# A hybrid attention layer on 8 cores: attention outputs turned by DMA, a beginning in half ticks, and a second PSUM bank for the queries

**Profiler page.** The page is one execution under the profiler, slowest core; times in us unless marked ns, Lnnn a source line. Parts: engine busy times, 40 slices in busy tenths (PEclk is TensorE's granted clock), DMA queues, the critical chain, the costliest instruction groups (busy, mean ns, idle before and its releaser), DMA issues.

```text
span 2421.7 us, 57715 instructions; the slowest of 8 cores (2410.8 to 2421.7 us)
## 1 busy us (share of the span) xinstructions
PE 2218.5 (92%) x20964; PEld 1683.4 (70%) x20964; DVE 1019.3 (42%) x2275; ACT 1444.1 (60%) x3053; POOL 457.5 (19%) x713
## 2 busy tenths in 40 slices
PE   4698999799999899999999997999998898999999
PEld 3587887655555677666666666888887755776688
DVE  4555555588777640000000014435455466602222
ACT  3353534588887446999999972125445464449800
POOL 0000000067777740000000000000000057600000
PEclk9999999999999999999999999999999999999999
DMA  7553441467666233333333339842212131110066
GB/s 195 143 98 69 86 74 35 144 227 242 237 239 234 52 59 69 71 71 71 70 62 63 71 83 265 266 122 87 71 41 73 62 108 62 63 62 1 9 183 193
DMA packets 77334, 268.34 MB, mean 111 GB/s; under 512 B 8960, under 2 KB 54272, under 8 KB 54400
## 3 DMA queue, kind: packets, MB, share of 16 engines
q0 software_dynamic: 12336, 117.48, 22.1%
q1 hardware_dynamic: 46288, 130.38, 16.3%
q10 hardware_dynamic: 18432, 16.79, 2.0%
HBM read 324.42 MB, written 50.33 MB: 155 GB/s over the span
## 4 chain that ended last, share of the span: by engine, by line
PE 45%; ACT 25%; DMA 12%; issue 10%; DVE 7%; POOL 1%; DVEq 0%; ACTq 0%; SPq 0%; POOLq 0%
ACT PT L703 20%; PE psB L922 19%; PE psA L922 18%; DMA xf<-xall 5%; ACT xb L659 3%; PE psA L897 2%; DVE xb L736 2%; DMA xres<-xloc_p 2%; PE psA L938 2%; DMA xf<-xloc_p 2%; PE psB L929 1%; DMA ws<-w_grp 1%; DMA y<-ysb 1%; PE psA L950 1%; DVE qt L818 1%
## 5 line engine op out<-in xcount | busy, mean ns | idle before, releaser
L703 ACT ACTIVATE PT<-psA,negc 128x1536 bf16<-128x1536 f32 x448 | 619.3, 1513 | 3.1 <-PE psA L962 1.4
L922 PE MATMUL psB<-ws,xnT 128*128 128x256 bf16 x3584 | 435.9, 276 | 35.3 <-DVE VBE L796 32.4
L922 PE MATMUL psA<-ws,xnT 128*128 128x256 bf16 x3584 | 432.1, 274 | 3.3 <-DVE VBE L796 0.8
L975 PEld LDWEIGHTS psB<-VAE,PT 128*128 128x128 bf16 (+1 forms) x5248 | 329.5, 97 | 121.9 <-issue 27.9
L922 PEld LDWEIGHTS psB<-ws,xnT 128*128 128x128 bf16 x3584 | 345.3, 99 | 81.1 <-issue 38.9
L975 PE MATMUL psB<-VAE,PT 128*128 128x129 bf16 (+1 forms) x5248 | 374.7, 220 | 5.9 <-DVE OE L864 5.5
L922 PEld LDWEIGHTS psA<-ws,xnT 128*128 128x128 bf16 x3584 | 344.1, 98 | 50.9 <-issue 10.2
L962 PE MATMUL psA<-QTA,KAT 128*128 128x512 bf16 (+1 forms) x1312 | 359.2, 379 | 6.5 <-ACT PT L703 5.4
L864 DVE COPY OE<-psB 128x516 f32<-128x516 f32 x32 | 22.3, 696 | 676.4 <-PE psB L975 676.4
L676 ACT ACTIVATE junk<-wk 128x128 bf16<-128x128 f32 x612 | 184.0, 301 | 194.7 <-DVE wk L793 186.0
L659 ACT ACTIVATE xb<-xf 128x2048 bf16<-128x2048 f32 x94 | 179.5, 1910 | 158.6 <-PE psA L897 38.4
(11 more groups left out here) (96 smaller groups left out, 2558.4 us busy)
## 6 DMA issues: line engine op xcount, KB each, us to landing
xf<-xall SPq DMA_DIRECT2D x64, 1024.0 KB, 5.5
ws<-wbf POOLq DMA_DIRECT2D x39, 1024.0 KB, 5.2
wbf<-w_grp POOLq DMA_DIRECT2D x32, 1024.0 KB, 8.3
ws<-w_grp POOLq DMA_DIRECT2D x25, 1024.0 KB, 8.3
y<-ysb ACTq DMA_DIRECT2D x128, 128.0 KB, 4.9
xf<-xloc_p SPq DMA_DIRECT2D x14, 1024.0 KB, 6.1
xf<-xloc_s SPq DMA_DIRECT2D x10, 1024.0 KB, 10.3
rope<-rope_p SPq DMA_DIRECT2D x65, 128.0 KB, 5.4
```

Source lines behind the costliest of these rows:

```text
L703: ins = ACTE.activation(out=PT[p][:, 0:512 * n].rearrange("p (a n) -> p a n", a=n), in_=psA[:, 3 * tri:3 * tri + n, :], func=ACT.Exp, bias ...
L922: ins = PE.matmul(proj_bank(pu)[:, 0:n], lhsT=lhs, rhs=w[:, c, :], start=(c == 0), stop=(c == 15))
L975: ins = PE.matmul(pso(j), lhsT=pt[:m, i * 512 + j * 128:i * 512 + (j + 1) * 128], rhs=VAE[:m, vpos(s, c), g, 0:129], start=(s["u"] == 0 an ...
```

**Old kernel.**

- median of 3 runs: 2437.43 us (2432.44 to 2617.44)
- the profiled execution: 2422.75 us
- its span, slowest core: 2421.7 us (cores: 2410.8 to 2421.7)
- busy share of the span: PE 92%, ACT 60%, DVE 42%, POOL 19%
- mean granted TensorE clock: 0.983 of full speed
- DMA: 268 MB, mean 111 GB/s
- first norms and first window round: 0 to 162 us
- window heads, prompt: 162 to 455 us
- K and V, prompt: 455 to 800 us
- queries and gates, prompt: 800 to 935 us
- full attention, prompt: 935 to 1443 us
- output projection, prompt: 1450 to 1575 us
- window heads, sample: 1575 to 1941 us
- K and V, sample: 1941 to 2029 us
- queries and gates, sample: 2029 to 2107 us at the queries' end, attention from there
- full attention, sample: to 2297 us
- output projection, sample: 2305 to 2422 us

**Reference program.**

```python
def encoder_layer(h, norm_w, w_in, q_norm_a, k_norm_a, q_norm_b, k_norm_b, rpb, w_out, rope_tabs):
    u = rms_norm(h, norm_w) @ w_in
    qa, ka, va, za, qb, kb, vb, zb = jnp.split(u, split_points(), axis=-1)
    qa = apply_axial_rope(rms_norm(heads(qa), q_norm_a), rope_tabs)
    ka = apply_axial_rope(rms_norm(heads(ka), k_norm_a), rope_tabs)
    ya = global_gqa(qa, ka, heads(va)) * jax.nn.silu(za)          # 8 heads, 2 K/V heads, all tokens
    yb = neighbourhood_attention(rms_norm(qb), rms_norm(kb), vb, rpb) * jax.nn.silu(zb)   # 8 heads, 8x16 window
    return h + jnp.concatenate([ya, yb], axis=-1) @ w_out
```

**Change tried.** It has four parts.

**Beginning.** The prompt's norms are planned in half ticks, two for a tile, with one projection in each half instead of two in each tick. The scaling (`sc`) of a tile moves from one tick ahead of its transpose to the half tick ahead of it. The V product of the first window round is cast by ACT instead of DVE.

```diff
@@ bproj
-                              "what": ...
+                              "on_act": by_tile and name == "VBE", "what": ...
@@ aattn
             if it["end"]:
                 P.add("aoev", {**it, "pv": P.get("pv"), "e": P.num("oe") % 2}, oev=1, rl=1, og=1)
+                if (it["h"], it["qc"]) != (7, 1):
+                    i = P.num("ot") % 4
+                    P.add("ot", {**it, "og": P.get("og"), "i": i}, **{f"dot{i}": 16})
...
-        for h2 in range(4):
-            o = {"src": "OGA", "h2": h2, "pair": P.num("pair") % 2}
-            P.add("tr", {**o, "og": P.get("og")}, xtr=1)
-            o["xtr"] = P.get("xtr")
-            P.add("trev", {**o, "pv_at": P.get("pv")}, **{f"pr{o['pair']}": 1})
+        o = {"src": "OGA", "pair": P.num("pair") % 2}
+        P.add("tr", {**o, "og": P.get("og")}, xtr=1)
+        o["xtr"] = P.get("xtr")
+        P.add("trev", o, **{f"pr{o['pair']}": 1})
@@ outproj
-        ot = (P.get("pr0"), P.get("pr1"))
+        ot = [(name, P.get(name)) for name in ("dot0", "dot1", "dot2", "dot3", "pr0", "pr1")]
@@ norms
-        if ticks == 1:
-            yield from pipe(items, [(0, load), (3, tr), (3, trev), (2, sc), (1, sq)])
+        if ticks == 2:
+            spread = [it if n == 0 else {} for it in items for n in range(ticks)]
+            yield from pipe(spread, [(6, tr), (6, trev), (5, sc), (3, sq), (0, load)])
@@ the loop over SEQS
-            for i, _ in enumerate(norms(seq)):
-                if i == 6:
+            for i, _ in enumerate(norms(seq, 2)):
+                if i == 12:
                     P.add("rpb", {}, dcr=16)
-                if i == 8:
+                if i == 16:
                     issue()
                     issue()
                     hold[0] = False
-                if i >= 4:
-                    next(gen)
+                if i >= 8:
                     next(gen)
...
         battn(seq, 3, gen, 17, 0)
+        queries = aproj(seq)
+        ticks = seq["nk"] + 8
+        for i in range(17, ticks):
+            next(gen)
+            if i == 19:
+                P.add("qrope", {"tag": seq["tag"]}, gq=1)
+            if i >= ticks - 3:
+                next(queries)
@@ build_program
-        OTA = place("OTA", [128, 8, 1024], BF16, o_r + 43520)
+        OTA = place("OTA", [128, 8, 1024], BF16, o_x)
+        xfs = [place(f"xfs{i}", [128, D], F32, o_r + 21760 + 8192 * i) for i in range(2)]
+        xbs = [place(f"xbs{i}", [128, D], BF16, o_r + 43520 + 4096 * i) for i in range(2)]
...
+        def psT(s):
+            return (psA[:, 4, :] if s["dst"] == "QTA" and s["j"] % 2 == 0 else psB[:, 1, :]).bitcast(BF16)
@@ sync_program
+                elif kind == "ot":
+                    sp.wait_ge("og", s["og"])
+                    SP.dma_start_transpose(out=OTA[:, s["h"], s["qc"] * 512:(s["qc"] + 1) * 512].rearrange("p (j t) -> p j t", j=4),
+                                           in_=OGA[:, s["h"], s["qc"] * 512:(s["qc"] + 1) * 512]).then_inc(sem[f"dot{s['i']}"], 16)
@@ pool_program, wkv
                     po.wait_ge("xtr", at("xtr"))
+                    for i in range(4):
+                        po.wait_ge(f"dot{i}", at(f"dot{i}"))
@@ act_program
+                elif kind == "ev" and s.get("on_act"):
+                    ac.wait_ge("proj", s["proj"])
+                    ac.wait_ge("pv", s["pv_free"])
+                    ACTE.copy(out=VBE[s["hp"] % 2][:, s["slot"], :, 0:128], in_=heads(proj_bank(s["pu"])[:, 0:256])).then_inc(sem[f"ev{s['pu']}"], 1)
@@ dve_program, aoev
-                        z = OGA[:, s["qc"] * 4 + j, s["h"] * 128:(s["h"] + 1) * 128]
+                        z = OGA[:, s["h"], (s["qc"] * 4 + j) * 128:(s["qc"] * 4 + j + 1) * 128]
@@ pe_program
-                    for c in range(16):
+                    for c in range(4 if s["src"] == "OGA" else 16):
...
-                    pe.wait_ge("tcp", at("tcp"))
+                    pe.wait_ge("tcp", s["k"] - 1 if s["dst"] == "QTA" else s["k"])
```

48 lines of the change are left out of this document (27 added, 21 removed).

**Effect.** Faster: a run takes 1.0% less time than it did.

The changed kernel takes 2409.11 us (median of four, 2402.86 to 2415.18) where the kernel before took 2432.44 in the same rounds (median of three, 2432.36 to 2437.43). The ratio is estimated at 0.9897, 95% interval 0.9853 to 0.9942; timed again later, in other rounds, it was 0.9903 (0.9876 to 0.9929). So it is about 1% faster, which counts as "within 2%". The forecast was 2398 us and 39 us of gain; 23 to 26 came.

What follows compares the result with a forecast made beforehand. TensorE was taken as nearly full in the attentions, DMA at 0.88 in the first output projection, leaving room at beginning, seams and query loop. Terms -17 - 11.4 + 3 - 6 - 4.5 - 3 = -38.9 gave 2398 us; range 2370 to 2428.

Steps and rivals of the forecast that it cites:

- Half ticks and V on ScalarE: Beginning, norm ticks: tick falls from 7.40 to 5.52 us, 10.6 us of stall stay; -17 us (bounds -24 to -8).
- no wait for the V bank: Sign that the forecast is right: in the beginning TensorE no longer waits for the V bank (2.74 us before).
- 50 + 13.4 + 2 x 5.5 = 74.4 for the ninth tile's landing: Beginning: weight groups issued at about 50 us take 13.4, two tile loads 5.5 each, so the ninth tile lands at 74.4.
- Queries inside the K/V phase: Seam from K/V to queries: three query projections between the last K transposes save 5.7 us a group, -11.4 together (0 to -13).
- Rope table scaled earlier: K/V loop: scaling moved into a K/V tick delays that tick's load; +3 us (0 to +5).
- Second query bank: Query loop: transposes stop waiting for the previous copy; half the wait taken in each group, -6 us (0 to -13).
- Sample group's end: End of sample attention: 7 us of transposes go, some 2.5 return as slow-clock matmuls; -4.5 us (-3 to -6.5).
- Prompt group's end: End of prompt attention: output projection held by transfers, only DMA idle time near 1443 can be won; -3 us (0 to -6.4).
- the lower half: Prompt group's end: low share of the possible gain taken because the K/V weight load moves about 6 us earlier into residual loads.
- Transposing DMAs: Attention: fifteen of sixteen half heads transposed by DMA, taken as hidden; nearest row 4.9 us, other end 172 us.
- The slow rival: Transposing DMAs late, first output projection waits for all; at 20 us each +83, 2520 us; chance 0.09.
- Transfers hold the beginning and VectorE the query loop: Rival: beginning gains only 8 us, query bank 0, the rest as forecast; -24, 2413 us; chance 0.17.

**Why the prediction was right and wrong.**

The forecast's terms, in its order, against the differences of the table:

- *Half ticks and V on ScalarE*, -17: measured -8.7 to -10.4, with -1.5 behind it that was not foreseen (the cast's place in the projections that follow). The tick was right (5.52 us, as worked out), but the sign "no wait for the V bank" did not come (20.4 us of waits). The stall was mis-sized: 10.6 us was the estimate, but the third tile's transposes at 36.10 and the last at 110.00 leave 73.9 - 55.2 = 18.7 us. The step that failed is "50 + 13.4 + 2 x 5.5 = 74.4 for the ninth tile's landing". The groups were issued at 53.64, took with one tile 19.8 us (18.9 before, as I had it), the second tile took 7.2 instead of 5.5, and from its landing at 80.65 to its transposes 6.9 us went by instead of 4.7, two late tiles standing in a row. Together 3.6 + 0.9 + 1.7 + 2.2 = 8.4 of the 8.5 us between 79.1 and 87.58. That the two groups are half of the stall is shown by moving them (8.9 to 10.6 us); some 9 us stay without them, and their cause is open.
- *Queries inside the K/V phase*, -11.4: measured -6.0 and -5.0 at the seams. Right, and next late there is GpSimd, as said. In the sample group the query loop, with the second bank, is 1.0 us longer and without it 2.2 (129.7 against 127.5), so that much of the seam is paid back.
- *Rope table scaled earlier*, +3: measured +2.3 to +3.6, all of it in the prompt group and none in the sample group's K/V stage. Right in size; the table's 2.5 us of VectorE became 3.5 in the K/V loop.
- *Second query bank*, -6: measured 1.2 us in the sample group and nothing that can be read in the prompt group. Mis-sized, and near its own bound of 0: I took half of a wait as gain, but 2.6 us of the waits went and the time hardly moved, so something else holds the tick. The text says that VectorE's own work is nearly as long as the tick; it is busy 49.7 of the 66 us of the loop in the kernel before, so this is not what the trace shows, and what holds the tick is open. The addition on VectorE has a median of 603 ns (409 to 1386) in the changed kernel's prompt group, against 556. The Trainium skill, "GPSIMD Engine Reference", section "Specifications", says that VectorE contends with GpSimd in instructions with two SBUF inputs, and the 0 worked out from it lay nearer than the -6; the longer addition agrees with it, but no run shows that this is what holds the tick.
- *Sample group's end*, -4.5: measured -5.8 and +2.0 to +3.2, so -2.6 to -3.8. Right, with the start of the projection at the lower clock level (2.1 us of it, by the starts above).
- *Prompt group's end*, -3: measured -6.2 and +5.7 to +8.5, so -0.5 to +2.3. The step that failed was the taking of "the lower half" of a gain: the text named the very collision (the K/V weights moving into the residual loads) and left it without a price. It eats the gain: with the load in its place the projection gives back 6.3 to 9.1 us, with the load moved 2.8, about what the sample group gives back too. That 2.8 is the second thing left out here: the lower clock level at the start was priced in the sample group alone.
- *Transposing DMAs*: landing in 5.4 us (median), not 172; attention stages unchanged, no wait of TensorE for one. The slow rival fell. The Trainium skill, "VectorE: DVE Perf Modes", section "The three transpose paths", gives 1309 ns a block, from which 5.2 us was estimated; the trace agrees (5.4), and nothing here shows the strided case.

By the rivals, the time lies nearest to "Transfers hold the beginning and VectorE the query loop" (2413, measured 2409): bank at 0, beginning near its lower bound. I gave it 0.17 because the ticks of before waited for VectorE and not for loads. Its mechanism is not quite what came: on core 7 six of the ten steps between tiles take 5.5 to 5.9 us, so loads do not hold the loop throughout; one long stall does.

The range (2370 to 2428) held the time, but the gain of 23 to 26 us lies at or below the lower edge of the forecast's own 25 to 48. Three terms missed, all to the same side. Part of the nearness of 2398 to 2409 is luck: 2383.9 was moved up by 14.7 us to a median of 2437.43, and against the 2432.44 of the result above it would have been 9.7, and the forecast 2393.6.

**What to carry to other kernels.**

When a stage is started earlier, list every load whose issue moves with it and price each against the loads that it now meets: a load of 4 MB that nobody needs for 500 us cost 14 us beside the output projection, 7 beside the window weights and nothing behind the first window round. A mean DMA share of 0.85 in a stage does not tell whether transfers hold it: look for the one late transfer and for what was issued beside it, and move that. And before moving work onto another engine to free a busy one, see what stands ahead of it in that engine's order: the same cast brought nothing that can be read in half ticks and made whole ones 13 us longer.

**What the runs showed of the hardware.**

- A transposing DMA of 128 x 512 two-byte elements from on-chip memory to on-chip memory landed in 2.3 to 8.6 us (median 5.4), and put 544 packets on its queue (16,320 for 30). Thirty of them raised the DMA share of the attentions from 0.35 to 0.39 and from 0.07 to 0.14, and lengthened neither.
- One load of K/V weights (2 MB landed, 4 MB read) held residual tiles of 128 KB that were issued beside it: one was awaited for 15.45 us, against 2.42 without it. Moving the load gave 14.4 to 14.9 us.
- Behind the gap of 13.6 us TensorE ran at its lower clock level: 1.86 us instead of 1.03 for the eight matmuls there, and a granted clock of 0.92 in that stretch, against 0.99 in the run without the load.
- A matmul stage started behind 64 transposes has its first four groups of eight begun within 2.62 us on every core, behind four transposes within 4.0 to 4.9 (medians), so some 2 us of what the shorter seam gains go back.
